# Constants and decays prepared in the first dense stage, and the last group's norm taken into the first retention head, in a hybrid backbone layer

**Profile.** One profiled execution on the slowest core, in us unless ns is written; L12 is line 12 of the kernel. 1 busy time (PEld: TensorE's weight loads), 2 busy tenths in 40 slices (PEclk: granted clock), 3 DMA queues, 4 the chain that ended last, 5 costly groups with the idle time before them and its releaser, 6 DMA issues.

```text
span 1493.5 us, 20968 instructions; the slowest of 8 cores (1486.7 to 1493.5 us)
## 1 busy us (share of the span) xinstructions
PE 1231.2 (82%) x6892; PEld 628.6 (42%) x7009; DVE 587.4 (39%) x1297; ACT 522.6 (35%) x1046; POOL 96.7 (6%) x133
## 2 busy tenths in 40 slices
PE   1788999999936789884666563899999999999995
PEld 0334444444414455553444431344434444444442
DVE  2342111212544666663657544333375122221145
ACT  2452111100435476665555555112156111110021
POOL 1000000000000021122001010000000000000000
PEclk9999999999967999997878876899999999999997
DMA  9907974564280203220220335133313063322313
GB/s 180 218 0 119 164 126 73 87 114 69 66 218 1 43 22 65 51 29 19 36 33 14 51 58 171 31 52 56 62 19 57 6 108 57 48 39 40 49 41 138
DMA packets 20891, 105.64 MB, mean 71 GB/s; under 512 B 2098, under 2 KB 8498, under 8 KB 13234
## 3 DMA queue, kind: packets, MB, share of 16 engines
q0 software_dynamic: 12240, 77.63, 31.9%
q1 hardware_dynamic: 8546, 26.66, 5.2%
HBM read 161.98 MB, written 15.74 MB: 119 GB/s over the span
## 4 chain that ended last, share of the span: by engine, by line
PE 68%; DVE 11%; ACT 7%; issue 7%; DMA 4%; POOL 1%; DVEq 1%; ACTq 0%; another core or an unknown queue 0%; POOLq 0%; SPq 0%
PE P L512 15%; PE P L518 15%; PE P L538 15%; PE P L912 5%; PE P L568 3%; PE P L928 3%; DMA sb_adas<-w_ada 2%; PE P L760 2%; PE P L555 2%; PE P L931 1%; DMA o_sc<-sb_m_Cpr 1%; PE P L946 1%; DVE sb_acc L1013 1%; PE P L770 1%; ACT sb_xT L1753 1%
## 5 line engine op out<-in xcount | busy, mean ns | idle before, releaser
L512 PE MATMUL P<-sb_uT,sb_ring 128*128 128x512 bf16 x1027 | 250.5, 384 | 18.1 <-ACT sb_uT L1630 15.7
L518 PE MATMUL P<-sb_uT,sb_ring 128*128 128x512 bf16 x1038 | 250.5, 382 | 0.9
L1050 DVE TENSOR_TENSOR sb_hT<-sb_sa,P 128x512 bf16<-128x512 f32 x132 | 90.8, 688 | 362.2 <-PE P L518 352.1
L538 PE MATMUL P<-sb_hT,sb_ring 128*128 128x512 bf16 x1032 | 228.0, 379 | 1.3
L1658 ACT ACTIVATE sb_sa<-P 128x512 f32<-128x512 f32 x132 | 78.7, 596 | 338.2 <-PE P L512 338.1
L512 PEld LDWEIGHTS P<-sb_uT,sb_ring 128*128 128x128 bf16 x1056 | 103.1, 99 | 142.2 <-issue 23.2
L518 PEld LDWEIGHTS P<-sb_uT,sb_ring 128*128 128x128 bf16 x1056 | 104.2, 99 | 127.5 <-issue 5.2
L538 PEld LDWEIGHTS P<-sb_hT,sb_ring 128*128 128x128 bf16 x1056 | 103.0, 98 | 125.0 <-issue 2.3
L1612 ACT ACTIVATE sb_sq<-sb_xT 128x512 f32<-128x512 f32 x96 | 56.9, 622 | 209.3 <-DVE sb_xT L1057 162.5
L568 PE MATMUL P<-sb_ring,sb_uT 128*128 128x512 bf16 x361 | 90.2, 390 | 13.4 <-ACT sb_r_rgs L1708 12.1
L1057 DVE SCALAR_TENSOR_TENSOR sb_xT<-P,sb_modG,sb_xT 128x512 f32<-128x512 f32 x48 | 36.0, 751 | 148.3 <-PE P L538 148.2
(11 more groups left out here) (229 smaller groups left out, 1394.7 us busy)
## 6 DMA issues: line engine op xcount, KB each, us to landing
sb_ring<-w_ffn POOLq DMA_DIRECT2D x22, 1024.0 KB, 10.3
sb_adal<-w_ada POOLq DMA_DIRECT2D x14, 1024.0 KB, 12.7
sb_ring<-w_ffn POOLq DMA_DIRECT2D x16, 704.0 KB, 7.0
sb_ring<-w_up POOLq DMA_DIRECT2D x8, 896.0 KB, 8.9
x_spill<-sb_xT SPq DMA_DIRECT2D x3, 2048.0 KB, 10.9
sb_xT<-x_spill SPq DMA_DIRECT2D x1, 6144.0 KB, 22.3
y<-sb_xT SPq DMA_DIRECT2D x6, 1024.0 KB, 4.0
sb_adas<-w_ada POOLq DMA_DIRECT2D x4, 1024.0 KB, 25.3
```

The lines of the kernel that those rows point to most:

```text
L512: ins = e.matmul(out=P[pi][:], lhsT=v[:, kc, 0, q * 128:(q + 1) * 128], rhs=uT[:, kc, g_slice(g)], start=(kc == 0), stop=(kc == 7))
L518: ins = e.matmul(out=P[pi + 1][:], lhsT=v[:, kc, 1, q * 128:(q + 1) * 128], rhs=uT[:, kc, g_slice(g)], start=(kc == 0), stop=(kc == 7))
L538: ins = e.matmul(out=P[4 + k % 2][:], lhsT=v[:, f, :], rhs=hT[n][f][:, g_slice(g)], start=(f == 0), stop=(f == 21))
L1050: e.tensor_tensor(out=hT[n][2 * i + q][:, g_slice(g)], in0=sa[n][k % 2][:], in1=P[2 * (k % 2) + 1][:], op=ALU.mult).then_inc(*h_ready[n].a ...
```

**Timings so far.**

| what | us |
|---|---|
| time, median of 3 runs (lowest to highest) | 1517.96 (1505.32 to 1532.44) |
| the profiled execution's own time | 1495.04 |
| its span on the slowest core | 1493.5 |
| TensorE busy in the span | 1231.2 (82%) |
| VectorE, ScalarE busy | 587.4, 522.6 |
| end of the last down matmul of the first dense stage (L538, 409.64 + 10.52) | 420.2 |
| `pe_ms` of the last group (float32) | 425.48 to 427.5 |
| first matmul of head 0 (L555) | 447.48 |
| first matmul of `pe_ret_b` of head 0 (L555) | 490.73 |
| load of `consts` | 435.87 to 446.8 |
| `x_spill<-sb_xT`, from issue to landing, median | 10.9 |
| `sb_ring<-w_rB`, from issue to landing, median; head 0's was issued at 411.21 | 11.7 |

**Reference program.**

```python
x = x + 0.5 * g1 * swiglu(modulate(rmsnorm(x, n1), sh1, sc1), w1, w3, w2)   # first dense stage, D_FF = 2816
u = modulate(rmsnorm(x, n2), sh2, sc2)                                      # the norm of the mixer
# mixer, branch A: bidirectional retention, 4 heads, dk = 128, dv = 256, chunks of 128
rq, rk, rv, rg = heads(u @ w_in)
rq, rk = rope(rq), rope(rk)                      # latent tokens only
lg = log_sigmoid(ret_decay_logit)                # one decay per direction and head
dmat = where(i >= j, exp((i - j) * lg), 0)       # decays inside a chunk
o = (rq @ rk.T * dmat) @ rv + (rq * exp((i + 1) * lg)) @ state
state = exp(128 * lg) * state + (rk * exp((127 - j) * lg)).T @ rv
r = headnorm(o_fwd + o_bwd) * silu(rg)
# mixer, branch B: bidirectional mLSTM, with input and forget gates from u and a running maximum
x = x + g2 * (merge(r, m) @ w_out)
x = x + 0.5 * g3 * swiglu(modulate(rmsnorm(x, n3), sh3, sc3), ...)
y = rmsnorm(x)
```

**Patch.**

- `consts`, `ones1`, `identb` and the small decay tiles get memory of their own; `consts2`, `ta` and `tb` are put over the buffer `tm[1][3]`, and `hac` of the mLSTM over part of `xT`. The norms have three `sq` buffers, only that of the second dense stage keeps four.
- SP loads `consts` after the third group of x, and `consts2` once the first norm is applied.
- VectorE makes `ones1` and `identb` in up unit 20, and ScalarE and VectorE make the decays in steps during the first down units.
- `gate_mixer` no longer waits for the last group of `uT`. Its `pe_ms` stands behind the third piece of head 0; `rstd`, `tm` and apply stand between the rotary steps and the evacuations of head 0. The gates' pieces move to later places, and the last of them into `ret_b`.
- The reload of `xT` waits for the mLSTM's last norm.

The diff, cut:

```diff
         def norm_mem(n, where):
-            sq[n] = [sb("sq%d_%d" % (n, i), [128, 512], F32, where) for i in range(4)]
+            sq[n] = [sb("sq%d_%d" % (n, i), [128, 512], F32, where) for i in range(4 if n == 2 else 3)]
             acc[n] = [sb("acc%d_%d" % (n, i), [128, 512], F32, where) for i in range(2)]
-            rstd[n] = [sb("rstd%d_%d" % (n, i), [128, 512], F32, where) for i in range(2)]
+            rstd[n] = ([Wq[:, 4 * i:4 * i + 4, :].rearrange("p a b -> p (a b)") for i in range(2)] if n == 2 else
+                       [sb("rstd%d_%d" % (n, i), [128, 512], F32, where)[:] for i in range(2)])
             tm[n] = [sb("tm%d_%d" % (n, i), [128, 512], F32, where) for i in range(4)]
...
             e.wait_ge(*y_ps[0].end())
             e.wait_ge(*ada_ps.end())
             e.wait_ge(*mod_ready.end())
-            e.wait_ge(*u_ready[1].end())
...
         def pe_gates_lin(e):
             e.wait_ge(*d_mG.after('w'))
+            e.wait_ge(*u_ready[1].end())
...
                     if h > 0:
                         pe_ret_rest(e, h - 1, at)
-                    elif at == 1:
+                    elif at == 2:
+                        pe_ms(e, 1, 2)
+                    elif at == 6:
                         pe_gates_lin(e)
-                    elif at == 5:
+                    elif at == 9:
                         pe_gates_cum(e)
-                    elif at in (8, 10):
-                        pe_gates_max(e, (at - 8) // 2)
+                    elif at in (10, 11):
+                        pe_gates_max(e, at - 10)
...
             pe_ffn(e, 0)
-            pe_ms(e, 1, 2)
-            gate_mixer(e)
             e.wait_ge(*d_consts.after('consts'))
             e.wait_ge(*mxc_ready.after('identb'))
...
                     if k == 43:
                         dve_mod(e, 1)
+                    if k == 20:
+                        e.memset(ones1[:], 1.0).then_inc(*mxc_ready.at('ones1'))
+                        e.wait_ge(*d_consts.after('consts'))
+                        e.tensor_copy(out=identb[:], in_=ident).then_inc(*mxc_ready.at('identb'))
...
                 if n == 0 and (dc, g) == (3, 2):
                     dve_mod(e, 2)
+                if n == 0 and k % 2 == 0 and k < 12:
+                    dve_decay(e, k // 2)
...
-            for dc in range(8):
-                dve_tm(e, n + 1, 2, dc)
...
+        def dve_decay(e, at):
+
+            if at == 0:
+                e.wait_ge(*d_consts2.after('consts2'))
+                e.wait_ge(*dec_act.after('ln'))
+                e.tensor_scalar(out=nlg[:], in0=lg[:], scalar1=1.0, scalar2=None, op0=ALU.mult).then_inc(*dec_dve.at('nlg'))
...
+            elif at < 5:
+                h = at - 1
...
-                dve_gates_first(e)
+                for dc in LOW:
+                    dve_tm(e, 1, 2, dc)
             dve_rope(e, h, 1)
             if h > 0:
                 for at in (2, 3, 4):
                     dve_ret_rest(e, h - 1, at)
             else:
-                dve_decay(e)
+                for dc in HIGH:
+                    dve_tm(e, 1, 2, dc)
             dve_rope(e, h, 2)
             if h > 0:
                 for at in (5, 6, 7):
                     dve_ret_rest(e, h - 1, at)
             else:
+                dve_gates_first(e)
+            dve_rope(e, h, 3)
+            if h == 0:
                 dve_gates_cum(e)
-            dve_rope(e, h, 3)
             dve_kw(e, h, 0)
...
+            if h == 0:
+                dve_gates_last(e)
...
+        def dve_gates_last(e):
             e.wait_ge(*g_act.after('flr'))
...
+                    if n == 0 and k % 2 == 0 and k < 10:
+                        act_decay(e, k // 2)
...
-            act_rstd(e, n + 1, 2)
-            for dc in range(8):
-                act_apply(e, n + 1, 2, dc)
-
-        def act_decay(e):
-            e.activation(out=lg[:], in_=sm('dlogit'), func=AF.Exp, scale=-1.0).then_inc(*dec_act.at('exp'))
-            e.wait_ge(*dec_act.after('exp'))
-            e.activation(out=lg[:], in_=lg[:], func=AF.Ln, bias=cv[:, 2:3], scale=1.0).then_inc(*dec_act.at('ln'))
-            e.wait_ge(*dec_dve.after('lg128'))
-            e.activation(out=gch[:], in_=lg128[:], func=AF.Exp).then_inc(*dec_act.at('gch'))
-            for h in H4:
+            if n == 2:
+                act_rstd(e, 3, 2)
...
-                elif t == 0:
+                elif t == 1:
+                    act_rstd(e, 1, 2)
+                    for dc in LOW:
+                        act_apply(e, 1, 2, dc)
+                elif t == 2:
+                    for dc in HIGH:
+                        act_apply(e, 1, 2, dc)
+                elif t == 4:
                     act_gates_lf(e)
-                elif t == 1:
-                    act_decay(e)
-            if h == 0:
-                act_gates_exp(e)
...
             act_ret_vg(e, h, 9)
+            if h == 0:
+                act_gates_exp(e)
...
+            e.wait_ge(*d_x[2].after('x'))
+            e.dma_start(out=consts[:], in_=consts_d).then_inc(*d_consts.at('consts'))
+            e.wait_ge(*u_ready[0].end())
+            e.dma_start(out=consts2, in_=consts2_d).then_inc(*d_consts2.at('consts2'))
             for g in G3:
                 e.wait_ge(*tm_ready[1].after((g, 7)))
                 e.dma_start(out=xs_d[:, g], in_=xT[:, g]).then_inc(*x_spilled[g].at('x'))
             gate_mixer(e)
-            e.dma_start(out=consts[:], in_=consts_d).then_inc(*d_consts.at('consts'))
-            e.dma_start(out=consts2[:], in_=consts2_d).then_inc(*d_consts2.at('consts2'))
...
+            e.wait_ge(*m_norm.end())
```

More of the change, by code:

```diff
@@ L115, in build_program @@
         mhalf = sb("mhalf", [128, NT], F32)
+        consts = sb("consts", [128, CW], F32)
+        ones1 = sb("ones1", [128, 128], F32)
+        identb = sb("identb", [128, 128], BF16)
+        Mh = sb("r_Mh", [128, 4, 128], F32)
+        lg = sb("r_lg", [128, 8], F32)
+        nlg = sb("r_nlg", [128, 8], F32)
+        lg127 = sb("r_lg127", [128, 8], F32)
+        lg128 = sb("r_lg128", [128, 8], F32)
+        gch = sb("r_gch", [128, 8], F32)
+        wkt = sb("r_wkt", [128, 8], F32)
         P = [es.enter_context(nc.psum_tensor("P%d" % i, [128, 512], F32)) for i in range(8)]
@@ L128, in norm_mem @@
         def norm_mem(n, where):
-            sq[n] = [sb("sq%d_%d" % (n, i), [128, 512], F32, where) for i in range(4)]
+            sq[n] = [sb("sq%d_%d" % (n, i), [128, 512], F32, where) for i in range(4 if n == 2 else 3)]
             acc[n] = [sb("acc%d_%d" % (n, i), [128, 512], F32, where) for i in range(2)]
-            rstd[n] = [sb("rstd%d_%d" % (n, i), [128, 512], F32, where) for i in range(2)]
+            rstd[n] = ([Wq[:, 4 * i:4 * i + 4, :].rearrange("p a b -> p (a b)") for i in range(2)] if n == 2 else
+                       [sb("rstd%d_%d" % (n, i), [128, 512], F32, where)[:] for i in range(2)])
             tm[n] = [sb("tm%d_%d" % (n, i), [128, 512], F32, where) for i in range(4)]
         with ExitStack() as ph:
+            sa[0] = [sb("sa0_%d" % i, [128, 512], F32, ph) for i in range(2)]
             scT = sb("scT", [128, 8, 2], BF16, ph)
-            sa[0] = [sb("sa0_%d" % i, [128, 512], F32, ph) for i in range(2)]
             with ExitStack() as pn:
@@ L146, in build_program @@
         mx = ExitStack()
-        consts = sb("consts", [128, CW], F32, mx)
-        ones1 = sb("ones1", [128, 128], F32, mx)
-        identb = sb("identb", [128, 128], BF16, mx)
+        Wq = sb("r_Wq", [128, 8, 128], F32, mx)
         ident = consts[:, 0:128]
@@ L184, in build_program @@
                 rgs = [sb("r_rgs%d" % i, [128, n, 256], BF16, pr) for i, n in enumerate((8, 8, 4))]
[L185 to L195, removed]
                 rbn = sb("r_bn", [128, NT, 6], F32, pr)
@@ L204, in build_program @@
                 rec = [sb("m_rec%d" % i, [128, 2, 2], F32, pm) for i in range(2)]
-                hac = sb("m_hac", [128, NT, 128], F32, pm)
                 Cst = [sb("m_Cst%d" % i, [128, 2, 130], F32, pm) for i in range(2)]
@@ L242, in mos_of @@
             return mos2[:, ts] if h % 2 == 1 and ts.stop <= 8 else mos[:, ts]
+        consts2 = tm[1][3][:, 0:256]
+        ta, tb = tm[1][3][:, 256:384], tm[1][3][:, 384:512]
         iota_row = consts2[:, 0:128]
@@ L260, in build_program @@
         sTm = xflat[:, 10752:11520].bitcast(BF16)
+        hac = xflat[:, 5648:7184].rearrange("p (t n) -> p t n", t=NT)
         qmT2 = xflat[:, 0:512].bitcast(BF16)
@@ L1009, in dve_add @@
                     e.wait_ge(*ms_ps[n].after(g - 2))
-                e.tensor_tensor(out=acc[n][g % 2][:], in0=sq[n][(k - 1) % 4][:], in1=sq[n][k % 4][:], op=ALU.add).then_inc(*add_ready[n].at((g, dc)))
+                e.tensor_tensor(out=acc[n][g % 2][:], in0=sq[n][(k - 1) % len(sq[n])][:], in1=sq[n][k % len(sq[n])][:], op=ALU.add).then_inc(*add_ready[n].at((g, dc)))
             else:
                 e.wait_ge(*add_ready[n].after((g, dc - 1)))
```

(81 more changed lines are left out.)

**After the run.** The edit saved 3.1% of the run time.

| | before | after |
|---|---|---|
| time, median (lowest to highest) | 1511.64 us, 4 runs (1503.59 to 1532.44) | 1476.47 us, 4 runs (1461.85 to 1571.03) |
| ratio, first comparison | 1 | 0.9691 (0.961 to 0.9772) |
| ratio, second comparison | 1 | 0.9795 (0.9775 to 0.9814) |
| span of the profiled execution | 1493.5 us | 1461.0 us |
| end of the last down matmul, first dense stage | 420.2 us | 421.0 us |

The change makes the kernel faster. In some executions the cores of one die show a lower granted clock and take longer; the medians hold such executions, the ratios leave them out. The kernel before varied more than usual in the first comparison (1503.59 to 1532.44 us), so its ratio says 46.7 us; the second, narrower one says 31 us (0.0205 of 1496.25), and the spans say 32.5 us.

A forecast was written before the change was run, and what follows sets the result against it. TensorE was taken as starved between dense stage and head 0's second half: 70.5 us fall to 33 to 35, about 36 gained, plus 3 from exponentials, less 1 for the reload; net 38, so 1480 us, range 1460 to 1498.

The forecast's parts named there:

- The sum of the stretch: From the last down matmul to the start of head 0's second half: 33 to 35 us instead of 70.5.
- the weights' landing: After the dense stage: a stall of 1 to 2 us for the values' weights, which land only near 423 us.
- the gates' matmuls behind the applied norm: Between dense stage and head 0's second half: a 2 us stall of the gates' matmuls waiting for the applied norm.
- the chain of logarithm, rotary step and evacuation: Behind the gates' matmuls, before head 0's second half: a stall of some 3 us.
- The two terms for work: Between dense stage and head 0's second half: about 26 us of the same work at full clock, 2 us for the last group's sum.
- The moved exponentials: Soon after the running maximum, where ScalarE sits behind the gates' chain: 3 us more gained of a 6.7 us wait.
- The dense stage pays nothing: In the dense stage: VectorE and ScalarE have room for load and decays, as a 22-matmul down unit takes TensorE about 4.8 us.
- 1 us from the later reload: At the later reload of x: 1 us of the gain given back.
- The way to the other side: Interleaved norm serialises engines, decays hold down units: 38 us come back and 6 more, 1524 us; slower by over 2%: 0.02.

The follow-up runs named there:

- second comparison: The changed kernel run once more, with nothing further changed, against the kernel before: median 1465.04 us against 1496.25, ratio 0.9795 (0.9775 to 0.9814).

**Why the prediction was right, and where it was not.**

The forecast was 1480 us, 38 us less than before, and the kernel came out faster, at 1476.47 us in the comparison made for it. That the two times lie so close is luck: the forecast started from a median of 1517.96 us, 23 us above the 1495.04 us of the profiled execution before, and the profiled execution after took 1462.57 us. The change is worth 31 to 33 us, 5 to 7 us less than forecast: 44 us or so taken away, 12 us given back.

**Main cause.** TensorE stood idle between the dense stage and the second half of retention head 0, and the change filled that time. Of the 70.5 us between the last down matmul and that half's first matmul, some 40 us were waits (5.3 for the last sums, 20.0 for the identity, a small matrix cast from the loaded constants, 12.1 for an evacuation behind the decays, 2.5 for the running maximum). After the change the stretch is 33.2 us with 5.7 us of waits. So 34 of the 37.3 us are idle time; the other 3 us are for the most part matmuls that ran slowly behind it (the first 16 query matmuls took 3.57 us before and 1.91 after). Two parts were sized on the chip by putting them back: the norm put back alone brought the span from 1461.0 to 1472.7 us, the decays put back alone to 1473.3 us, and both together cost 22.4 us on one chip, against 24.0 for the sum of the two, so they very nearly add. What remains was not put back and is read from the waits: with norm and decays back in place, but the early constants and the gates' later places kept, the wait for the first query matmul was 8.8 us instead of 20.0 and that of the first score matmuls 2.8 us instead of 6.7.

**The sum of the stretch was right, its terms less so.** Forecast were 33 to 35 us for it (the terms as written, 26 + 2 + 1 to 2 + 2 + 3, add to 34 to 35), measured were 33.2. Of its stalls the weights' landing was put at 1 to 2 us (measured 0.4), the gates' matmuls behind the applied norm at 2 (2.9), the chain of logarithm, rotary step and evacuation at 3 (1.7 + 0.7). The sum has no term for slow matmuls behind a wait: after the 2.9 us the 16 value matmuls of one piece took 5.53 us, 1.9 more than the 3.62 us of another. The two terms for work covered this, 26 us where 24.7 were needed at full clock (27.57 busy, less 1.0 for the last sum and the 1.9), and 2 us for the last sum where 1.0 was. The moved exponentials were put at 3 us, and the wait that they stood behind shrank by 3.9 (6.7 to 2.8).

**The dense stage pays nothing.** This was assumed from a down unit's 4.8 us on TensorE. On one chip the dense stage ended at 423.6 us with the decays among its down units and at 423.7 us with them in head 0; on another at 421.0 and 421.9 us.

**The step that failed: "1 us from the later reload".** It cost 11.9 us (TensorE's wait ahead of the merge 11.2 to 23.1 us). The new wait stands there because the mLSTM's `hac` now lies in the part of `xT` that the reload of x overwrites. The forecast gives no working for its 1 us, and has no term for what stands behind the reload in SP's queue. There stand the last two stores of mLSTM states, 129 KB each, and the merge waits for them. Their time to landing was 22.4 us behind the 6 MB reload and 3.4 us ahead of it. Two runs show it from both sides: the kernel before with only the reload's new wait went to a ratio of 1.0075, 11 us slower, and the changed kernel with the stores issued first had a span of 1442.8 us instead of 1461.0 and a wait of 3.6 us. The old kernel already had 11.2 us of this; that row lies 500 us behind the change, outside the stretch whose rows the forecast used. That the stores' place behind the reload delays them is shown; whether by the order within the one queue or by DMA engines that both share is not, as no run put the stores on another queue.

The Trainium skill, page "DMA: Bandwidth & Descriptors", section "Queues, rings and completion order", says that on each DMA engine the descriptors of a queue are consumed in ring order, though a later one may finish its write first. The 22.4 and 3.4 us agree with it.

**Not foreseen, in the other direction.** Behind head 0's first half the kernel won another 8.4 us up to the merge. Of these 3.9 us are the shorter wait of the first score matmuls. Another 1.5 us or so lie right behind it: before, TensorE came out of the 6.7 us and ran the next 3.85 us at a granted clock of 0.61 (the third figure from the end):

```profile
501.50:505.35 3.85, 3.79 (x19) 2.28 (x21) 0.69 (x1) 2.71 (x4) 0.00 (x0) 0.61 0.00 0
```

The last 3.0 us are in the mLSTM, where the granted clock was 0.83 for 0.79 and TensorE's busy time for the same matmuls 156.8 us for 162.4. From the mLSTM's first matmul to the last one ahead of the merge it took 269.1 us before and 269.6 (core 3) with only the reload's wait added, but 266.2 after and 266.1 to 267.7 with norm, decays or both put back. So neither of these two nor the reload's wait brings the 3 us; what does was not settled by any run.

So the net is 37.3 + 8.4 - 11.9, less 0.8 us by which this dense stage ended later and 0.4 us in the rest: 32.6 us, to rounding the 32.5 us between the spans. The forecast had 36 + 3 - 1 = 38 us. It missed 12 us of loss, 10.9 of them the reload's, and 7 us of gain, and it comes so near because these cancel in part.

**The way to the other side did not come.** Engines that serialise each other would have kept the norm's cost; the norm put back cost 11.7 us, so most of its 14.1 us of idle time is indeed hidden.

**What to carry to other kernels.**

At a stage boundary, list what the next stage's first instructions truly need; tables, constants and small setup that depend on no data of the stage before can be made in its slack, and most of the next stage can start on the groups that are done while the last group is still being finished. When a transfer is moved later or a wait is put before it, look at everything behind it in the same queue and at who waits for that, anywhere in the kernel: here the wait that a buffer's reuse made necessary, far from the change, gave back a quarter of the gain (11.9 us), and issuing two stores ahead of the load instead won 18 us. Put short stores that someone waits for ahead of a long load that nobody needs yet.

**What the runs showed of the hardware.**

- A small store issued 0.5 us after a 6 MB load on the same queue landed with the load: 22.4 us for 129 KB, against 3.4 us when issued first. The reload itself kept its length (22.1 and 22.6 us).
- Idle time can cost more than its length. The first 16 query matmuls of head 0 took 3.57 us after 20.0 us of idle time, and after 8.8 us, and 1.91 us when they followed the dense stage at once; the float32 sum took 2.04 us after 5.3 us of idle time and 1.02 us right behind other matmuls. The granted clock of the stretch up to head 0's second half was 0.71 before and 0.90 after, between the two levels of 1.2 and 2.4 GHz (0.5 and 1). The Trainium skill, page "TensorE: Matmul & The Clock Gate", section "What's actually happening", has the slow level as the idle default and the fast one as what activity brings; the rows agree.
